# Reordering the first expert pair of a hybrid block kernel, and starting the expert sum from x plus the out-projection

### What does this kernel compute?

```python
def rmsnorm(x, g):
    return x * rsqrt(mean(x * x) + EPS) * g

def layer(x):
    h = rmsnorm(x, norm1_g)
    u, q, k, v, g_pool, g_attn = split(h @ w_in)
    merged = sigmoid(g_pool) * pool_mixer(u) @ w_pool_up + sigmoid(g_attn) * attention(q, k, v) @ w_attn_up
    x = x + merged @ w_out
    return x + moe(rmsnorm(x, norm2_g))

def moe(h):                               # top 4 of 32 experts, softmax over the four logits
    for e in experts:
        gu = h[tokens of e] @ w_gate_up[e] + b_gate_up[e]
        glu, lin = minimum(gu[:, :D], 7), clip(gu[:, D:], -7, 7)
        act = glu * sigmoid(1.702 * glu) * (lin + 1)
        out[tokens of e] += gate * (act @ w_down[e] + b_down[e])
    return out
```

### What was edited?

The first pair is written out on its own on ScalarE, VectorE and TensorE. TensorE now works it as gate even, gate odd, down even, gather, down odd: the table matmuls stay inside gate even, the transposes of the places and of the even activations move into gate odd, those of the odd activations into down even, and the gather goes to the banks `glu_b` and `lin_b`. SyncE issues the gate loads of experts 2 and 3 one after the other, and then the down loads. ScalarE copies `x1` (x plus the out-projection) into the four `acc` banks ahead of the first pair; the load of the down piece that overwrites `x1` waits for that, and x isn't loaded again at the end. The last four results are copied out of the banks, two by VectorE and two by ScalarE, where VectorE did four additions.

```diff
         x_sb = carve(area_x, 0, T, D)
-        x_again = gate_ring[:, 4:8, 0:FH]
         out_sb = gate_ring[:, 4:8, FH:2 * FH]
...
-        actT_last = carve(area_x, 0, FH // P, P)
+        actT_odd = carve(area_x, 0, FH // P, P)
...
             load_down(0, 3)
             sp.wait_ge(s_lg, T)
             load_down(0, 0)
-            sp.wait_ge(s_rest, T)
-            load_down(0, 2)
             sp.wait_ge(s_parts, 4)
             sp.wait_ge(s_parts_b, 1)
             load_down(0, 1)
+            sp.wait_ge(s_back, 2 * T)
+            load_down(0, 2)
 
             for half in range(2):
                 for c in range(NGATE):
                     sp.wait_ge(s_gu, half * KD + 2 * c + 2)
                     load_gate(2 + half, half, c)
-                for c in range((NDOWN // 2, 0)[half], NDOWN):
-                    sp.wait_ge(s_du, half * NDOWN + c + 1)
-                    load_down(half + 1, c)
+            for c in range(NDOWN // 2, NDOWN):
+                sp.wait_ge(s_du, c + 1)
+                load_down(1, c)
+            for c in range(NDOWN):
+                sp.wait_ge(s_du, c + 1 if c < NDOWN // 2 else NDOWN + c + 1)
+                load_down(2, c)
             with sp.Fori(2, EARLY) as i:
...
             down_of(e1, before, 1)
             for t in range(T):
-                sp.dma_start(x_again[:, 2 * t:2 * t + 2], x_t[:, t].rearrange("p (n f) -> p n f", f=FH)) \
-                  .then_inc(s_again, 16)
-            for t in range(T):
                 for n in range(2):
-                    sp.wait_ge(s_outv, 2 * t + n + 1)
+                    sp.wait_ge((s_outv, s_outa)[n], t + 1)
                     sp.dma_start(out_t[t, :, n * FH:(n + 1) * FH], out_sb[:, 2 * t + n]).then_inc(s_store, 16)
             sp.wait_ge(s_store, 16 * 2 * T)
...
+            for t in range(T):
+                for n in range(2):
+                    nc.scalar.activation(acc[2 * t + n][:], x1[:, t, n * FH:(n + 1) * FH], ACT.Copy).then_inc(s_back, 1)
...
-            pair(0, first=True)
+            act.wait_ge(s_glu, 1)
+            nc.scalar.activation(sig, glu, ACT.Sigmoid, scale=ALPHA).then_inc(s_sig, 1)
+            act.wait_ge(s_ptp, 1)
+            nc.scalar.activation(place_T.rearrange("p a b -> p (a b)"), y_b[:, 0:T * P], ACT.Copy).then_inc(s_pt, 1)
+            act.wait_ge(s_glu, 2)
+            nc.scalar.activation(sig, glu, ACT.Sigmoid, scale=ALPHA).then_inc(s_sig, 1)
+            for half in range(2):
+                act.wait_ge(s_du, (half + 1) * NDOWN)
+                for c in range(2):
+                    last = nc.scalar.activation(y_pair[half * SLOTS:(half + 1) * SLOTS, c * FH:(c + 1) * FH],
+                                                y_b[c * SLOTS:(c + 1) * SLOTS, :], ACT.Copy)
+                last.then_inc(s_y, 1)
...
+            for t in range(T):
+                act.wait_ge(s_sum, t + 1)
+                nc.scalar.activation(out_sb[:, 2 * t + 1], acc[2 * t + 1][:], ACT.Copy).then_inc(s_outa, 1)
...
-                src = (t_b, y_b)[r][:].rearrange("p (a n) -> p a n", n=P)
+            def evacuate_gather(r, banks=(t_b, y_b)):
+                src = banks[r][:].rearrange("p (a n) -> p a n", n=P)
                 g = pair_gain[:, 4 * r:4 * r + 4].unsqueeze(2).to_broadcast([P, 4, P])
...
             selector(0, slice(0, 1), s_sela)
+            selector(1, slice(1, 2), s_selb)
...
-            pair(0, lambda at, n: slice(at, at + n))
+            for half in range(2):
+                n1 = half + 1
+                dve.wait_ge(s_gu, n1 * KD)
+                nc.vector.tensor_scalar(glu, glu_b[:], LIMIT, None, ALU.min).then_inc(s_glu, 1)
+                nc.vector.tensor_scalar(lin, lin_b[:], LIMIT, -LIMIT, ALU.min, ALU.max).then_inc(s_sr, 1)
+                dve.wait_ge(s_glu, n1)
+                dve.wait_ge(s_sr, n1 + 1)
+                nc.vector.scalar_tensor_tensor(out=lin, in0=lin, scalar=1.0, in1=glu, op0=ALU.add,
+                                               op1=ALU.mult).then_inc(s_dve2, 1)
+                dve.wait_ge(s_dve2, n1)
+                dve.wait_ge(s_sig, n1)
+                tt(lin, lin, sig, ALU.mult).then_inc(s_actr, 1)
+                dve.wait_ge(s_aps, n1)
+                nc.vector.tensor_copy((actT, actT_odd)[half], t_b[:].rearrange("p (a n) -> p a n", n=P)) \
+                    .then_inc(s_actT, 1)
+                if half == 0:
+                    dve.wait_ge(s_ptp, 1)
+                    places(slice(2, 4))
+                    dve.wait_ge(s_onehot, 2)
+                    gated(slice(2, 4))
+                else:
+                    selector(0, slice(2, 3), s_sela)
+                    for n in range(2):
+                        dve.wait_ge(s_gps, 3 + n)
+                        evacuate_gather(n, (glu_b, lin_b))
...
             for t in range(T):
-                dve.wait_ge(s_again, 16 * T)
-                for n in range(2):
-                    dve.wait_ge(s_sum, t + 1)
-                    tt(out_sb[:, 2 * t + n], acc[2 * t + n][:], x_again[:, 2 * t + n], ALU.add).then_inc(s_outv, 1)
+                dve.wait_ge(s_sum, t + 1)
+                nc.vector.tensor_copy(out_sb[:, 2 * t], acc[2 * t][:]).then_inc(s_outv, 1)
...
-            def gather(r, third=None):
-
-                o = (t_b, y_b)[r]
+            def gather(r, third=None, banks=(t_b, y_b)):
+
+                o = banks[r]
                 first = True
...
+            def down(to, src, weight, ks):
+                for k in ks:
+                    f0 = (k // 4) * SLOTS
+                    w = weight(k)
+                    for c in range(2):
+                        last = mm(to[c * SLOTS:(c + 1) * SLOTS, :], src[:, k % 4, f0:f0 + SLOTS],
+                                  w[:, k // 2, k % 2, c * FH:(c + 1) * FH], False)
+                    if k % 2:
+                        last.then_inc(s_du, 1)
...
+            def first_even(k):
+                if k % 2 == 0:
+                    pe.wait_ge(s_dl[k // 2], 16)
+                return down_ring
+
+            def first_odd(k):
+                if k == 0:
+                    pe.wait_ge(s_early, 16 * (NDOWN // 2))
+                if k >= NDOWN and k % 2 == 0:
+                    pe.wait_ge(s_dl[k // 2], 32)
+                return early_down if k < NDOWN else down_ring
+
+            pe.wait_ge(s_sela, 1)
+            pe.wait_ge(s_sr, 1)
+            bias(glu_b, 0, bias_up, 0)
+            bias(lin_b, 0, bias_up, D)
+            gate_up(0, 0, range(KD), {2: by_expert, 4: expert_counts, 5: blocks_before, 7: over_items})
+            pe.wait_ge(s_selb, 1)
+            pe.wait_ge(s_sr, 2)
+            bias(glu_b, 1, bias_up, 0)
+            bias(lin_b, 1, bias_up, D)
+            gate_up(0, 1, range(0, KD // 4))
+            pe.wait_ge(s_place, 1)
+            pe.wait_ge(s_ids, 1)
+            for t in range(T):
+                last = nc.tensor.transpose(y_b[:, t * P:(t + 1) * P], place_g[:, t], ident[:])
+            last.then_inc(s_ptp, 1)
+            gate_up(0, 1, range(KD // 4, KD // 2))
+            act_transposed(1)
+            gate_up(0, 1, range(KD // 2, KD))
+            pe.wait_ge(s_pt, 1)
+            bias(y_b, 0, bias_down, 0)
+            pe.wait_ge(s_actT, 1)
+            down(y_b, actT, first_even, range(0, KD * 3 // 4))
+            act_transposed(2)
+            down(y_b, actT, first_even, range(KD * 3 // 4, KD))
+            pe.wait_ge(s_place, 2)
+            pe.wait_ge(s_sr, 3)
+            gather(0, banks=(glu_b, lin_b))
+            gather(1, banks=(glu_b, lin_b))
+            pe.wait_ge(s_y, 1)
+            bias(y_b, 1, bias_down, 0)
+            pe.wait_ge(s_actT, 2)
+            down(y_b, actT_odd, first_odd, range(KD))
+            pe.wait_ge(s_gev, 4)
+            pe.wait_ge(s_back, 2 * T)
```

More of the change, by code:

```diff
@@ L221, in hybrid_block_kernel @@
         s_hnT, s_hT2, s_hT3 = sem("x1_transposed"), sem("router_in_by_dve"), sem("router_in_by_act")
-        s_again, s_sum = sem("x_loaded_again"), sem("moe_sum_done")
+        s_back, s_sum = sem("x1_back_in_sum"), sem("moe_sum_done")
         s_swapped = sem("places_swapped")
@@ L245, in hybrid_block_kernel @@
         s_gps, s_gev = sem("gathered"), sem("gather_ready")
-        s_outv, s_store = sem("out_by_dve"), sem("out_stored")
+        s_outv, s_outa, s_store = sem("out_by_dve"), sem("out_by_act"), sem("out_stored")
         block = ctx.enter_context(nc.Block())
@@ L637, in _, with pair @@
             nc.scalar.activation(r_p, r_p, ACT.Exp).then_inc(s_softe, 1)
-            def pair(i, first=False):
+            for t in range(T):
+                for n in range(2):
+                    nc.scalar.activation(acc[2 * t + n][:], x1[:, t, n * FH:(n + 1) * FH], ACT.Copy).then_inc(s_back, 1)
+            def pair(i):
                 for half in range(2):
@@ L644, in pair @@
                         act.wait_ge(s_ptp, i + 1)
-                        if not first:
-                            act.wait_ge(s_comb, i)
+                        act.wait_ge(s_comb, i)
```

(89 more changed lines are left out.)

### What does the profiler show before the change?

How to read it: one execution, slowest core, us unless ns; L and a number is a source line. 1 busy time by engine, 2 the same in 40 slices (tenths; PEclk the granted TensorE clock), 3 DMA queues, 4 the chain that set the end, 5 groups by cost and what they waited for, 6 DMA issues and landing times.

```text
span 1107.2 us, 14000 instructions
## 1 busy us (share of the span) xinstructions
PE 1010.9 (91%) x5709; PEld 484.7 (44%) x5709; DVE 272.3 (25%) x477; ACT 167.0 (15%) x238; POOL 19.5 (2%) x37
## 2 busy tenths in 40 slices
PE   6999998899999988999989888888898888988997
PEld 5999998333333333333333333333333233333332
DVE  5665786211111111111111111111101011111112
ACT  5377433100000000000000000000000000000000
POOL 3200001000000000000000000000000000000000
PEclk9999998899999999999999999999999999999999
DMA  9944759999999999999999999999999999999998
GB/s 314 312 114 133 259 223 360 406 380 429 425 426 426 426 426 422 426 426 426 429 425 426 426 426 426 426 426 426 426 426 425 426 426 426 427 429 426 426 424 326
DMA packets 63592, 432.14 MB, mean 390 GB/s; under 512 B 6396, under 2 KB 27408, under 8 KB 30768
## 3 DMA queue, kind: packets, MB, share of 16 engines
q1 hardware_dynamic: 63560, 431.80, 94.7%
q10 hardware_dynamic: 8, 0.00, 0.0%
HBM read 430.73 MB, written 1.05 MB: 390 GB/s over the span
## 4 chain that ended last, share of the span: by engine, by line
PE 47%; DMA 42%; DVE 5%; SPq 3%; issue 2%; ACT 1%; DVEq 0%
PE bank L1066 46%; DMA gate_ring<-in_w_gate_up_dram 35%; DMA down_ring<-in_w_down_dram 6%; SPq L351 2%; DVE area_x L1016 1%; PE bank L1359 1%; DVE area_x L689 1%; DVE area_x L1000 1%; DVE area_x L1001 1%; DMA raw<-in_w_in_dram 1%; SPq L412 0%; DVE area_m L689 0%; SPq L422 0%; DVE area_x L1004 0%; DVE w_lo L689 0%
## 5 line engine op out<-in xcount | busy, mean ns | idle before, releaser
L1066 PE MATMUL bank<-gate_ring,area_m 128*64 128x512 f32 x2048 | 456.9, 595 | 44.6 <-DMA gate_ring<-in_w_gate_up_dram 44.6
L1066 PEld LDWEIGHTS bank<-gate_ring,area_m 128*64 128x64 f32 x2048 | 144.6, 136 | 335.5 <-issue 259.1
L1066 PE MATMUL bank<-down_ring,area_x 128*64 128x512 f32 x1008 | 227.5, 600 | 18.3 <-DVE area_x L1016 12.0
L1000 DVE TENSOR_SCALAR area_x<-bank 128x512 f32<-128x512 f32 x30 | 20.7, 691 | 664.7 <-PE bank L1066 664.7
L1066 PEld LDWEIGHTS bank<-down_ring,area_x 128*64 128x64 f32 x1008 | 70.4, 138 | 157.0 <-issue 133.2
L1066 PE MATMUL bank<-area_m 128*128 128x128 bf16 (+5 forms) x976 | 116.6, 282 | 1.8 <-DVE area_m L689 1.1
L1066 PEld LDWEIGHTS bank<-area_m 128*128 128x128 bf16 (+4 forms) x976 | 73.9, 115 | 54.3 <-issue 49.9
L642 ACT ACTIVATE area_x<-area_x 128x512 f32<-128x512 f32 x30 | 18.9, 630 | 459.2 <-DVE area_x L1000 459.2
L651 ACT ACTIVATE area_m<-bank 64x512 f32<-64x512 f32 x60 | 35.5, 591 | 291.3 <-PE bank L1066 290.9
L1066 PE MATMUL bank<-w_hi,act_in 128*128 128x256 f32 x320 | 61.3, 292 | 1.7 <-DVE act_in L725 1.7
L1066 PE MATMUL bank<-act_in,w_hi 128*128 128x256 f32 x320 | 58.4, 284 | 0.0
(11 more groups left out here) (181 smaller groups left out, 461.1 us busy)
## 6 DMA issues: line engine op xcount, KB each, us to landing
gate_ring<-in_w_gate_up_dram SPq DMA_DIRECT2D x128, 2048.0 KB, 27.9
down_ring<-in_w_down_dram SPq DMA_DIRECT2D x126, 1024.0 KB, 21.8
raw<-in_w_in_dram SPq DMA_DIRECT2D x16, 1024.0 KB, 10.9
raw<-in_w_out_dram SPq DMA_DIRECT2D x4, 1024.0 KB, 5.0
raw<-in_w_pool_up_dram SPq DMA_DIRECT2D x2, 1024.0 KB, 11.5
raw<-in_w_attn_up_dram SPq DMA_DIRECT2D x2, 1024.0 KB, 5.1
early_down<-in_w_down_dram SPq DMA_DIRECT2D x2, 1024.0 KB, 9.3
area_x<-in_x_dram SPq DMA_DIRECT2D x2, 512.0 KB, 3.8
```

Of the source, the lines that this page charges most:

```text
L1000: nc.vector.tensor_scalar(glu, glu_b[:], LIMIT, None, ALU.min).then_inc(s_glu, 1)
L1066: return nc.tensor.matmul(o, lhsT, rhs, start=start, stop=True, skip_group_check=True)
```

### How fast was the old version?

| what | before |
|---|---|
| median of 3 runs | 1107.52 us (1105.84 to 1108.16) |
| profiled execution, its own time | 1109.0 us |
| profiled execution, span | 1107.2 us |
| TensorE busy | 1010.9 us (91%) |
| VectorE busy | 272.3 us (25%) |
| ScalarE busy | 167.0 us (15%) |
| loads moved | 432.14 MB, mean 390 GB/s |
| chain of waits | PE 47%, DMA 42%, DVE 5% |

### Faster or slower?

New time over old: 0.9965, so close to no change.

| | before | after |
|---|---|---|
| median | 1107.26 us (1105.27 to 1108.67, 11 runs) | 1103.35 us (1101.13 to 1105.03, 11 runs) |
| ratio to before | | 0.9965, 95% interval 0.9957 to 0.9974 |
| profiled execution, span | 1107.2 us | 1099.4 us |

The change makes the kernel faster by 3.9 us; the interval of the ratio allows 2.9 to 4.8 us. The two profiled executions differ by 7.8 us, more than that: the one of after is the fastest of its runs (1101.13 us), and the one of before, with 1109.0 us, took longer than any of the 11.

A forecast was written before the change was run, and what follows sets the result against it. The prediction took the kernel to be bound by its loads from the first pair on: 1107.5 - 4.4 (dry queue) - 1.2 (end) = 1101.9 us, between 1099.5 and 1104.8.

The forecast's parts named there:

- The bound and the main cause: First pair: loads bound the kernel from there on; starting the odd gate behind the even one saves 4.4 us of dry queue.
- the order of the loads decides, and not TensorE's time in the pair: First pair: TensorE's idle time and low clock mostly vanish too, but the loads decide; 4.4 us counted.
- TensorE's idle time and clock: First pair, 210 to 216 us: 2.5 us idle and clock of 0.66 and 0.77 mostly vanish; no separate gain counted.
- The arrival of the down pieces: First pair: expert 1's down pieces land near 242 and 244.5 us, where down odd wants them; pair ends near 246.5.
- the way to a slower kernel that I had named: Behind first pair: down odd waits 5 us or more, queue runs dry, 1110 us; slower by over 0.2% given 0.03.
- The end: Before the last store: four VectorE additions take 2.48 us; two engines with two copies each need half, saving 1.2 us.
- The reload of x: End of the kernel: the load of x wasn't last there, so dropping it pays nothing.

The follow-up runs named there:

- old load order: Kernel after with TensorE's new order kept, but SyncE issues expert 1's two down pieces ahead of expert 3's gate loads, as before: 1118.94 us, ratio 1.0103.
- sum and copies alone: Kernel before with ScalarE copying x1 into the sum's banks, no reload of x, last results copied out by VectorE and ScalarE; orders otherwise old: 1106.87 us, ratio 0.9995.
- TensorE padded: Kernel after with the down bias matmuls of the first even expert issued 9 times instead of once, ahead of down even: 1103.39 us, ratio 0.9961.
- order alone: Kernel after with the new order of loads and matmuls only: x loaded again and added at the end, no copies of x1: 1102.83 us, ratio 0.9965.

### Why was the prediction right, and where one term of it was wrong?

The prediction was 1101.9 us, from 4.4 us less of dry queue and 1.2 us less at the end. Measured were 1103.35 us, inside its range of 1099.5 to 1104.8, and 3.9 us less than before where 5.6 had been said. The new order of the first pair's loads and matmuls is the cause: it closed a gap of 4.4 us in the queue of loads. The other half of the change gave nothing that could be measured. The 4.4 us alone would have given 1103.1 us; that this lies within 0.3 us of the median is closer than the runs' spread of 3.9 us allows one to count on.

- **The bound and the main cause: right.** Nearly all of the kernel behind the first pair is bound by its loads, which move 425 GB/s from 240 to 1090 us. So a gap in the queue is never made up. Before, the queue ran dry in the first pair, because the next load in line was a down piece whose slot TensorE freed only during down even. I had the odd gate start at about 212 us in the new order; it started at 208.44 in an execution that ran 3.1 us ahead of the one of before, so at 211.5 on the clock of that one. With the odd gate ahead of down even, and the gate loads ahead of the down pieces, the gap is gone (423 to 434 GB/s in each window of 6 us). Counted in bytes the queue gains 4.4 us there. That is the shortfall read from the kernel before, within the 0.2 us or so of this count. With the new order of loads and matmuls, and the old end, the kernel took 1102.83 us against 1107.37: the whole gain.
- **That the order of the loads decides, and not TensorE's time in the pair: right, and shown by the opposite case.** With the new order of the matmuls and the old order of the loads, TensorE ended the pair 2.1 us earlier than in the changed kernel, and the kernel took 1118.94 us, since the queue was empty for some 16 us (12 us, and the shortfall of the windows beside them). The changed kernel itself ends the pair at 245.41 us against 249.79 before; less the 3.1 us that its execution was ahead already, that is only 1.3 us sooner, where the queue gained 4.4. With 1.7 us of added matmuls in the changed kernel the time stayed at 1103.39 us, but down odd's wait for its pieces fell from 2.05 to 0.96 us there and the pair's end didn't move; that shows slack in TensorE and no more. What TensorE's order does is to free the slots in the order in which the loads need them. Whether the new order of the loads would pay with TensorE's old order was not run.
- **TensorE's idle time and clock: half right.** I had said that the 2.5 us of idle time and the low clock would mostly vanish, without counting on it. The granted clock rose from 0.66 and 0.77 to 0.83 and 0.88. Of the idle time 1.74 us stayed, where TensorE waits for VectorE to read the banks, and 2.05 us came in down odd. The kernel became faster all the same.
- **The arrival of the down pieces: 2 us too early, without cost.** I had the two down pieces of the odd expert at 242 and 244.5 us and the end of the pair at 246.5. In the profile of the changed kernel down odd took them at 241.15 and 243.64 and the pair ended at 245.41, but that execution ran 3.1 us ahead: on the clock of the kernel before that is 244.2, 246.7 and 248.5. The MB that lie ahead of the first piece, itself included, had been moved by 239.1 us, 2 us before the matmul that waited for it began; what fills those 2 us isn't settled. Down odd waited 2.05 us in all. The slots for the next gate loads still came free before the queue needed them (427, 422 and 429 GB/s in the three windows from 240 to 258 us), and the way to a slower kernel that I had named, a wait of 5 us or more, didn't come about.
- **The end: wrong, 1.2 us predicted, none measured.** I took the last store to follow the last result. Two engines do have the last result ready 1.0 us sooner, yet from the last group of matmuls to the end it takes 6.4 us in either kernel, and 6.4 us too where only the sum and the copies were changed (1106.87 us against 1107.37, ratio 0.9985 to 1.0005). What bounds the end is the output's own transfer: 1.05 MB at about 385 GB/s are 2.7 us, running without a gap from the first store. The first store is issued 1.96 us behind the first of those matmuls in the kernel before and 1.89 us in the changed one, since the first quarter takes one VectorE operation of some 0.7 us in both. The three others were always ready before the queue reached them: before, one was added every 0.62 us, and the transfer of one takes 0.68.
- **The reload of x: right, it was worth nothing that these runs can show.** With the reload and the additions kept the kernel took 1102.83 us, without them 1103.35, the same within the runs' spread.

The loads' rate is what the Trainium skill states in "HBM Reference", Specifications (TRN2): about 425 GB/s for a core that streams alone, bounded by its 16 DMA engines. By that, the trace agrees: 425 GB/s over 850 us.

### What carries over to other kernels?

In a kernel that is bound by one queue of loads in fixed order, read where the queue runs dry, add up the missing bytes, and ask which load stands first in line there and what frees its slot. Reordering the consumers only paid here with the loads issued in the new order as well; with the old order of the loads it cost 11.6 us. A stage that ends with stores is measured from the first store: as long as each piece is ready before the queue reaches it, as with 0.62 us for a result against 0.68 us for its store here, faster production of the later ones buys nothing. To compare two single profiles, compare the bytes moved by a given time ahead of the change first, and take off the lead that is there already.

### What was not expected: the same code starts up to 3 us apart

All these kernels run the same instructions for the first 170 us, yet the lead in bytes at 210 us runs from 0 to 3.1 us. It arises in TensorE's first matmuls. Windows of 3 us of the kernel before:

```profile
15.00:18.00 3.00, 3.00 (x15) 3.00 (x16) 3.00 (x7) 3.00 (x7) 1.81 (x1) 1.00 1.09 348
18.00:21.00 3.00, 3.00 (x17) 3.00 (x17) 2.86 (x4) 2.04 (x3) 0.00 (x0) 1.00 1.10 349
21.00:24.00 3.00, 3.00 (x28) 3.00 (x27) 2.42 (x2) 1.69 (x1) 0.00 (x0) 1.00 1.10 349
```

and of the kernel after:

```profile
15.00:18.00 3.00, 3.00 (x27) 3.00 (x26) 3.00 (x7) 3.00 (x7) 1.44 (x1) 1.00 1.10 348
18.00:21.00 3.00, 3.00 (x27) 3.00 (x26) 2.72 (x3) 2.24 (x2) 0.00 (x0) 1.00 1.10 349
21.00:24.00 3.00, 3.00 (x27) 3.00 (x26) 2.62 (x2) 1.92 (x2) 0.00 (x0) 1.00 1.10 348
```

Before, TensorE does 15 and 17 matmuls in two windows and then 28; after, it does 27 in each. The matmuls of one kind start 0.21 us apart in the first case and 0.12 us in the second, a ratio of 1.8, near that of TensorE's two levels, 1.2 and 2.4 GHz. That it is the clock is inferred from this; the column of the granted clock says 1.00 in all six rows. In the other executions the counts of these two windows were 16 and 18 (old load order, lead 0.2 us), 15 and 27 (sum and copies alone, 1.3 us), 15 and 28 (TensorE padded, 1.1 us) and 26 and 27 (order alone, 2.5 us): by and large, the more matmuls come early, the larger the lead. Counted from 12 us, the kernel after has begun 63 matmuls by 21 us and the one before 38; the 25 missing ones at 0.12 us each are 3.0 us, the whole lead (an estimate). It is there in full when SyncE issues the loads of the out-projection's weights, at 100.77 us after and 103.82 before. That the spread of the runs of one kernel, 3.4 us before and 3.9 us after, has the same source is likely but was not measured.

The Trainium skill, "TensorE: Matmul & The Clock Gate", Part 1, says that the number of slow matmuls at a kernel's start varies from run to run. By that, the trace agrees: some 30 of them before, none in these windows after.
